# Values of four forgetting pairs in one projection, kept in DRAM, and the causal mask of the forgetting pairs on GpSimd

### What does this kernel compute?

```python
u = rmsnorm(h, pre_norm_g)
proj = u @ w_in            # cq, ckv, k_pe, z_mla, fq, fk, fv, f_logit, z_fox, gate_a, gate_b
o_mla = causal_block_attention(q_m, k_m, v_mla, MLA_SCALE)           # 16 heads, 96 wide, values 64
y_mla = (o_mla * silu(z_mla)) @ w_br_mla
cum = cumsum(log_sigmoid(f_logit + fox_forget_b))
o_fox = causal_block_attention(fq, fk, fv, FOX_SCALE, cum)           # logit[t,s] += cum[t] - cum[s]
y_fox = (o_fox * silu(z_fox)) @ w_br_fox
mixed = (sigmoid(gate_a) * y_mla + sigmoid(gate_b) * y_fox) @ w_out
h = h + rmsnorm(mixed, post_norm_g)
# causal_block_attention: s = where(key_pos <= query_pos, s, -inf); softmax(s) @ v
```

### What does the change do?

The values of the forgetting pairs are no longer projected pair by pair (for each block of 128 keys 8 matmuls of 128 columns, evicted to where the value matmuls read them). A new projection "w" takes one block of keys and the value weights of four pairs, 512 columns: 8 matmuls, one eviction into a small tile VS, and one DMA to a DRAM tensor Vd. There are 33 for pairs 0 to 3, which the plan places in MLA pairs 1 to 6, and 33 for pairs 4 to 7, placed in forgetting pairs 0 to 3. SyncE then loads each pair's values from Vd: the first class of nine blocks into one of two tiles during the pair before, the other three classes once the pair before is done. For forgetting pairs alone, the mask matmul is dropped; GpSimd writes zeros into the diagonal 128x128 of the exponentials with an affine select, and the value matmul waits for that; the groups with and without a diagonal block alternate; and the multiplication with the gate moves from GpSimd to VectorE.

```diff
-def score_groups(M):
+def score_groups(mla, M):
     ...
-    return groups
+    if mla:
+        return groups
+    plain, masked = [g for g in groups if not g[-1][3]], [g for g in groups if g[-1][3]]
+    out = []
+    while plain or masked:
+        out += plain[:1] + masked[:1]
+        plain, masked = plain[1:], masked[1:]
+    return out
+def selected(G):
+    return not G.mla and G.blocks[-1][3]
...
+V_FIRST = {pair: (0, 2, 3, pair % 2) for pair in range(1, 7)}
+V_SECOND = {0: (1, 3, 4, 2), 1: (1, 3, 4, 2), 2: (1, 3, 4, 2), 3: (1, 2, 0, 0)}
...
-        vs = [("v", mla, pair, c, b) for b in V_BLK[c]]
+        vs = [("v", mla, pair, c, b) for b in V_BLK[c]] if mla else []
...
+        n = (V_FIRST if heads[at][0] else V_SECOND).get(heads[at][1], (0, 0, 0, 0))[M]
+        for k in range(n):
+            items.insert((k + 1) * len(items) // (n + 1) + (k > 0), ("w", False, wide[0] // NB, wide[0], wide[0] % NB))
+            wide[0] += 1
...
                     plan.append(("score", G))
+                    if unmasked:
+                        plan.append(("mask", unmasked.pop(0)))
+                    if selected(G):
+                        unmasked.append(G)
                     if len(late) == 3:
                         plan.append(("value", late.pop(0)))
...
-            elif p.kind == "v":
-                j, cc = c // 8, c % 8
-                blk = p.i[0] + j
-                qt.wait_ge(wbig_in[2], (p.mla, p.pair))
-                t = te.matmul(out[:, j * 128:(j + 1) * 128], lhsT=uT[:, cc, blk * 128:(blk + 1) * 128], rhs=WBIG[2][:, cc, :],
-                              start=(cc == 0), stop=(cc == 7))
+            elif p.kind == "w":
+                qt.wait_ge(wv_in, (p.pair, 3))
+                t = te.matmul(out, lhsT=uT[:, c, p.i * 128:(p.i + 1) * 128], rhs=WV4[:, c, :], start=(c == 0), stop=(c == 7))
...
-                          start=True, stop=(not diag))
-            if diag:
+                          start=True, stop=(not diag or not G.mla))
+            if diag and G.mla:
                 t = te.matmul(ST[s][:, j, 0:128], lhsT=ident_bf[:, :], rhs=maskneg[:, :], start=False, stop=True)
...
-        qt.wait_ge(exp_done, G.n)
+        if selected(G):
+            qt.wait_ge(pool_done, ("mask", G.n))
+        else:
+            qt.wait_ge(exp_done, G.n)
...
+            else:
+                qt.wait_ge(v_in[key_class(blk)], (G.pair, 1))
...
+        if p.kind == "w":
+            if p.c >= 2:
+                qv.wait_ge(v_saved[p.c % 2], p.c - 2)
+            if p.pair == 1:
+                qv.wait_ge(values_done, score_end[True, 7, 3])
+            vector_copy(VS[p.pair][p.c % 2], out.rearrange("p (q n) -> p q n", q=4), ("proj", u))
+            return
...
+        if not G.mla:
+            tok = slice(G.M * 512, (G.M + 1) * 512)
+            qv.wait_ge(dve_done, ("norm",) + key)
+            qv.wait_ge(dve_done, sz[G.M])
+            ve.tensor_tensor(out=OGB[orow, G.pair, tok], in0=TMP[orow, :], in1=SZ[orow, tok], op=ALU.mult).then_inc(*dve_done.up(("og",) + key))
...
+    def pool_mask(G):
+        P = PT[G.n % 4][:, len(G.blocks) - 1, 0:128]
+        qg.wait_ge(exp_done, G.n)
+        ge.affine_select(out=P, in_=P, pattern=[[1, 128]], compare_op=ALU.is_ge, fill=0.0, base=0, channel_multiplier=-1).then_inc(*pool_done.up(("mask", G.n)))
+        qg.wait_ge(pool_done, ("mask", G.n))
...
+            elif what == "proj" and it.kind == "w":
+                qs.wait_ge(dve_done, ("proj", it.uses[0][0]))
+                se.dma_start(out=Vd[4 * it.pair:4 * it.pair + 4, :, it.i, :].rearrange("q p n -> p q n"), in_=VS[it.pair][it.c % 2]).then_inc(*v_saved[it.c % 2].up(it.c, 16))
...
+    def sync_values(pair, c):
+        b0, nb = (0, NB0) if c == 0 else (NB0 + 8 * (c - 1), 8)
+        tile, t0 = (values0(False, pair), 0) if c == 0 else (V1, b0 - NB0)
+        for h in range(2):
+            se.dma_start(out=tile[:, t0:t0 + nb, 128 * h:128 * h + 64], in_=Vd[pair, :, b0:b0 + nb, 64 * h:64 * h + 64]).then_inc(*v_in[c].up((pair, h), 16))
```

More of the change, by code:

```diff
@@ L112, in matmuls @@
 def matmuls(p):
+    if p.kind == "w":
+        return 8, 512
     if p.kind == "v":
@@ L205, in columns @@
         return out
+    wide = [0]
     heads = [(mla, pair) for mla in (True, False) for pair in range(8)]
@@ L209, in attention_plan @@
     late = []
+    unmasked = []
     for at, (mla, pair) in enumerate(heads):
@@ L212, in attention_plan @@
             items = items_of(at, M)
-            groups = score_groups(M)
+            groups = score_groups(mla, M)
             total, work = columns(items), 2 * sum(g[0][1] * len(g) for g in groups)
@@ L230, in attention_plan @@
             place(items, 1 << 30)
+    for G in unmasked:
+        plan.append(("mask", G))
     for G in late:
@@ L260, in build_program @@
     outd = dram("out", [NOWN, D], kind="ExternalOutput")
+    Vd = nc.dram_tensor("values", [8, 128, NB, 128], BF16, kind="Internal").ap()
     TKd = nc.dram_tensor("tk_rows", [128, T], BF16, kind="Internal").ap()
@@ L339, in build_program @@
     CSN = view(OGBf, 8192, [128, NOWN], F32)
+    WV4 = view(OGBf, 16384, [128, 8, 512], BF16)
+    VS = [[view(base, 30720 + i * 1024, [128, 4, 128], BF16) for i in range(2)] for base in (OGAf, OGBf)]
     ANGs = view(OGBf, 24576, [128, NB, 16], F32)
@@ L400, in build_program @@
     bias_in = [signal("bias_rows_in%d" % i) for i in range(2)]
+    wv_in = signal("wv_in")
+    v_saved = [signal("v_saved%d" % i) for i in range(2)]
+    v_in = [signal("v_in%d" % i) for i in range(4)]
     chw_in = [signal("chw_in%d" % i) for i in range(8)]
@@ L602, in tensor_value @@
         for j, (blk, n, off, diag) in enumerate(G.blocks):
-            for u in made[G.mla, G.pair, "v", key_class(blk)]:
-                qt.wait_ge(dve_done, ("proj", u))
+            if G.mla:
+                for u in made[G.mla, G.pair, "v", key_class(blk)]:
+                    qt.wait_ge(dve_done, ("proj", u))
+            else:
+                qt.wait_ge(v_in[key_class(blk)], (G.pair, 1))
             t = te.matmul(OP[G.slot_o][:, off:512], lhsT=value_block(G, blk), rhs=PT[G.n % 4][:, j, 0:n],
@@ L682, in tensor_program @@
         tensor_branch(0, freed)
-        qt.wait_ge(pool_done, ("og", False, 7, 1, 3))
+        qt.wait_ge(dve_done, ("og", False, 7, 1, 3))
         tensor_branch(1, freed)
@@ L901, in vector_proj @@
             if (p.i, 1) in sz:
-                qv.wait_ge(pool_done, sz[p.i, 1])
+                qv.wait_ge(*sz[p.i, 1])
             qv.wait_ge(act_done, ("tanh", u))
@@ L934, in vector_norm @@
         if ("tmp", G.head) in sz:
-            qv.wait_ge(pool_done, sz["tmp", G.head])
+            qv.wait_ge(*sz["tmp", G.head])
         ve.transpose(out=RT[drow, :], in_=OP[G.slot_o][drow, :]).then_inc(*dve_done.up(("rt0",) + key))
@@ L943, in vector_norm @@
         ve.tensor_tensor(out=TMP[orow, :], in0=OP[G.slot_o][orow, :], in1=RT[drow, :], op=ALU.mult).then_inc(*dve_done.up(("norm",) + key))
-        sz["tmp", G.head] = sz[G.M, G.head] = ("og",) + key
+        sz["tmp", G.head] = sz[G.M, G.head] = (pool_done if G.mla else dve_done, ("og",) + key)
+        if not G.mla:
[3 more added lines that the diff above has]
+            ve.tensor_tensor(out=OGB[orow, G.pair, tok], in0=TMP[orow, :], in1=SZ[orow, tok], op=ALU.mult).then_inc(*dve_done.up(("og",) + key))
     def vector_attention(sz):
@@ L1108, in pool_attention @@
         pool_weights(3, G_FQ, False, 0)
+        pool_value_weights(0)
         qg.wait_ge(pool_done, "tkones")
@@ L1117, in pool_attention @@
                     turn = pool_next_weights(it, turn)
+            elif what == "mask":
+                pool_mask(it)
             elif what == "value" and it.last:
@@ L1122, in pool_attention, with pool_value_weights @@
                     turn = None
-                pool_gated(it, sz[it.M])
+                if it.mla:
+                    pool_gated(it, sz[it.M])
+    def pool_value_weights(half):
+        qg.wait_ge(pe_done, ("cs", 3))
+        for k in range(4):
+            ge.dma_start(out=WV4[:, :, k * 128:(k + 1) * 128], in_=w_grp[G_FV + 4 * half + k, :, :].rearrange("p (c n) -> p c n", c=8)).then_inc(*wv_in.up((half, k), 16))
     def pool_next_weights(p, turn):
         used = p.uses[-1][0]
-        if p.mla and p.kind == "z":
+        if p.kind == "w":
+            if p.pair == 0:
+                qg.wait_ge(proj_done, used)
+                pool_value_weights(1)
+        elif p.mla and p.kind == "z":
             pool_weights(0, *((G_ZM, True, p.pair + 1) if p.pair < 7 else (G_ZF, False, 0)), used)
@@ L1133, in pool_next_weights @@
                 return p.pair + 2
-            pool_weights(p.pair - 5, (G_FK, G_FV)[p.pair - 6], False, 0, used)
+            if p.pair == 6:
+                pool_weights(1, G_FK, False, 0, used)
         elif not p.mla and p.pair < 7:
-            slot, first = {"z": (0, G_ZF), "k": (1, G_FK), "v": (2, G_FV), "q": (3, G_FQ)}[p.kind]
```

(62 more changed lines are left out.)

### What does the profiler show before the change?

The page is one execution under the profiler, slowest core; times in us unless marked ns, Lnnn a source line. Parts: engine busy times, 40 slices in busy tenths (PEclk is TensorE's granted clock), DMA queues, the critical chain, the costliest instruction groups (busy, mean ns, idle before and its releaser), DMA issues.

```text
span 2031.9 us, 35319 instructions; the slowest of 8 cores (2024.9 to 2031.9 us)
## 1 busy us (share of the span) xinstructions
PE 1908.5 (94%) x11787; PEld 977.1 (48%) x11787; DVE 962.8 (47%) x1666; ACT 1344.4 (66%) x1827; POOL 351.6 (17%) x441
## 2 busy tenths in 40 slices
PE   4779899999999999999999999999999999999997
PEld 3544444444444444555555555565555554444443
DVE  7876566565546656443434334343434342212226
ACT  4648688888888888767676767667676768311122
POOL 5841010111101111001010101010110111102434
PEclk9879899999999999999999999999999999999999
DMA  6610000000000000001010101000010101225234
GB/s 189 186 42 10 16 11 1 10 1 10 5 6 10 1 11 2 11 4 22 3 22 3 22 3 22 3 13 11 9 16 4 22 2 22 42 39 97 42 112 199
DMA packets 26735, 63.78 MB, mean 31 GB/s; under 512 B 3584, under 2 KB 8000, under 8 KB 26496
## 3 DMA queue, kind: packets, MB, share of 16 engines
q0 software_dynamic: 14896, 23.43, 7.7%
q1 hardware_dynamic: 11664, 38.09, 5.8%
HBM read 74.65 MB, written 9.19 MB: 41 GB/s over the span
## 4 chain that ended last, share of the span: by engine, by line
PE 83%; ACT 6%; DVE 5%; issue 4%; DMA 2%; POOL 1%; ACTq 0%; DVEq 0%; SPq 0%; POOLq 0%
PE ST L588 24%; PE OP L605 21%; PE PJ L560 6%; PE PJ L555 6%; PE PJ L539 5%; ACT ARENA L748 4%; PE ST L651 3%; PE ST L653 3%; PE PJ L564 3%; ACT FLr L748 1%; PE PJ L653 1%; PE OP L653 1%; PE OP L651 1%; PE PJ L651 1%; PE ST L591 1%
## 5 line engine op out<-in xcount | busy, mean ns | idle before, releaser
L748 ACT ACTIVATE ARENA<-ST 128x1024 bf16<-128x1024 f32 (+3 forms) x1056 | 897.7, 869 | 293.8 <-PE ST L588 188.3
L588 PE MATMUL ST<-ARENA 128*128 128x512 bf16 (+7 forms) x2112 | 572.6, 346 | 21.7 <-ACT FLr L748 7.6
L785 DVE CAST ARENA<-PJ 64x512 bf16<-64x512 f32 (+3 forms) x594 | 326.0, 567 | 440.5 <-PE PJ L555 137.3
L605 PE MATMUL OP<-ARENA 128*128 128x512 bf16 (+3 forms) x1584 | 428.1, 346 | 0.0
L748 ACT ACTIVATE FLr<-ST 128x1024 bf16<-128x1024 f32 (+3 forms) x352 | 305.5, 868 | 96.4 <-PE ST L588 54.1
L588 PEld LDWEIGHTS ST<-ARENA 128*128 128x128 bf16 (+1 forms) x2112 | 181.1, 98 | 251.9 <-issue 129.8
L605 PEld LDWEIGHTS OP<-ARENA 128*128 128x128 bf16 x1584 | 145.0, 97 | 141.7 <-issue 2.2
L1153 POOL TENSOR_TENSOR OGBf<-TMP,ARENA 64x512 bf16<-64x512 f32 x64 | 73.6, 1150 | 673.2 <-DVE TMP L943 673.2
L1153 POOL TENSOR_TENSOR OGAf<-TMP,ARENA 64x512 bf16<-64x512 f32 x64 | 73.6, 1150 | 574.8 <-DVE TMP L943 573.5
L560 PE MATMUL PJ<-WBIG,uT 128*128 128x128 bf16 x2112 | 150.3, 219 | 0.1
L560 PEld LDWEIGHTS PJ<-WBIG,uT 128*128 128x128 bf16 x2112 | 133.3, 97 | 33.8 <-issue 1.8
(11 more groups left out here) (205 smaller groups left out, 2002.5 us busy)
## 6 DMA issues: line engine op xcount, KB each, us to landing
OGAf<-xl SPq DMA_DIRECT2D x24, 512.0 KB, 4.9
WBIG<-w_grp POOLq DMA_DIRECT2D x48, 256.0 KB, 3.6
out<-ARENA SPq DMA_DIRECT2D x16, 512.0 KB, 2.7
uT<-xl SPq DMA_DIRECT2D x13, 512.0 KB, 11.1
ARENA<-xl SPq DMA_DIRECT2D x12, 512.0 KB, 4.9
WBIG<-w_bra POOLq DMA_DIRECT2D x8, 256.0 KB, 4.2
TKreg<-w_brf POOLq DMA_DIRECT2D x8, 256.0 KB, 4.2
TKreg<-w_grp POOLq DMA_DIRECT2D x8, 256.0 KB, 4.9
```

The source lines that it names most:

```text
L588: t = te.matmul(ST[s][:, j, 0:n], lhsT=key_block(G, blk)[0:rows, :], rhs=QX[G.head][0:rows, G.M * 512 + off:(G.M + 1) * 512], start=True, ...
L605: t = te.matmul(OP[G.slot_o][:, off:512], lhsT=value_block(G, blk), rhs=PT[G.n % 4][:, j, 0:n], start=(G.first and j == 0), stop=(G.last a ...
L748: ae.activation(out=PT[it.n % 4][:, 0:ng, 0:it.width], in_=ST[it.n % 2][:, 0:ng, 0:it.width], func=AF.Exp, scale=float(MLA_SCALE if it.mla ...
L785: ve.tensor_copy(out=out, in_=in_).then_inc(*dve_done.up(*event))
```

### How fast was the old version?

| what | value |
|---|---|
| time, median of 3 runs (lowest, highest) | 2103.74 us (2031.31, 2280.82) |
| the profiled execution's own time | 2032.94 us |
| its span (slowest of 8 cores; 2024.9 to 2031.9) | 2031.9 us |
| PE (TensorE matmul) busy | 1908.5 us, 94% |
| ACT (ScalarE) busy | 1344.4 us, 66% |
| DVE (VectorE) busy | 962.8 us, 47% |
| POOL (GpSimd) busy | 351.6 us, 17% |
| chain that ended last | PE 83%, ACT 6%, DVE 5%, issue 4%, DMA 2% |

### Did it help?

New time over old: 1.0074, so slower.

The changed kernel takes 2047.64 us (median of 4 runs, 2046.21 to 2049.22). Against the kernel before that is a ratio of 1.0074, 95% interval 1.0061 to 1.0087: about 15 us slower.

The account below looks back on a forecast made before the run. TensorE was taken to bound the kernel where the change acts. 2032 - 13 (masks) - 16 (MLA idle filled) + 9 (idle in late forgetting pairs) + 3 (select) = 2015 us; predicted 2014 us, between 1978 and 2056.

Parts of the forecast that it names:

- The wide matmuls save nothing: Value projections on TensorE: four 128-column matmuls equal one of 512 columns (0.22 us), so 116 us of projection stay 116 us.
- The moved work fills half the idle of the MLA pairs, 16 us: MLA pairs 1 to 6: 58 us of value projections move in; half of 31 us TensorE idle is filled, saving 16 us.
- Taking 58 us out of the late forgetting pairs leaves 17 us of idle, and alternating long and short groups halves it, to 9 us: Forgetting pairs 4 to 7: about 5% of 330 us, 17 us, becomes idle; interleaved short groups halve it, adding 9 us.
- 256 masks at 0.05 us, 13 us, less 3 us for values that wait for the select: Forgetting pairs: dropping 256 mask matmuls saves TensorE about 13 us; 3 us allowed for GpSimd's select between exp and value.
- The way to slower that was named: All 256 selects hold the value matmul up by 0.3 us, GpSimd serving them late behind weight loads: about 2090 us.
- The gating on VectorE lies off the path: The gating on VectorE, like the stores and loads, lies off the path; it has no term in the sum.

### Why was the prediction wrong?

The main cause, outright: with both losses mended the change gains 16 us (0.9919 of the time before, 2016.9 to 2018.1 us); as it stood it took 1.0074, so it lost 31 us in two places. One is where three added projections stand among the matmuls of the MLA pairs, the other the alternating order of long and short groups in the forgetting pairs. With the three projections moved from the set M = 3 to the set M = 1 of their pairs, the kernel took 0.9995 of the time before; with the old order of groups, 0.9993.

- **The wide matmuls save nothing: right.** Four of 128 columns (0.055 us each) were put equal to one of 512 (0.22). A run of three wide ones took 0.65 us, 0.217 each. The Trainium skill's page "TensorE: Matmul & The Clock Gate", in "Wait — 56ns, not 53.3ns?", gives 55.6 and 215.7 ns from start to start at the higher clock, and the trace agrees; its section "Back-to-back issue gap" gives 81 and 131 ns for real kernels, by which the wide form would have saved much, and no stretch here shows that.
- **The moved work fills half the idle of the MLA pairs, 16 us: the step that failed.** The 33 projections of 1.73 us, 57 us, made MLA pairs 1 to 6 55.0 us longer, so 2 us were hidden and not 16. In the twelve sets M = 1 and M = 2 it even held: 30 projections, 52 us, made these sets only 32 us longer (the sets M = 1 went from 14.6 to 16.5 us, the sets M = 2 from 27.0 to 30.5), so 20 us were hidden. But three more stood in the last sets of MLA pairs 1, 3 and 5, and these grew by 8.7, 7.2 and 7.3 us, 23 us for 5.2 us of work. The extra item pushed a query projection across the point where the first head ends. VectorE then normalized that head before it evicted the projection, TensorE waited 3.02 us for the bank, and the granted clock from 530 to 535 us was 0.68. Put last in the same sets, the same projections cost 12 us less; with them moved to the sets M = 1, some 17 us of the 57 were hidden, close to the 16 of the step. The idle time had been read as an average, room that any work could fill; what decides is what the added work stands in front of.
- **Taking 58 us out of the late forgetting pairs leaves 17 us of idle, and alternating long and short groups halves it, to 9 us: the second step that failed, wrong in sign.** The idle was put too high (at 5% of 330 us; these four pairs took 421 us, which by the same rule is 18): with only the value projections moved (masks as matmuls, groups in the old order), pairs 4 to 7 took 375.6 us against 421.0, 45 us less for 54 us of value matmuls that went away there (123 blocks, 8 matmuls of 0.055 us each), so 9 us came back as idle, without any alternation. That the sum has 9 us too is luck. Alternating long and short groups added 14 us to the forgetting pairs with the select, and 15 us with the mask as a matmul. There are two score buffers: a long group's scores wait for a long exp, and then ScalarE waits for them. In pairs 1 to 6, which became 10.8 us longer by the order, the waits of the scores for ScalarE went from 9.9 to 17.4 us. Another 4.4 us are scores of diagonal groups, which the alternation puts early in a set, waiting for VectorE to evict their keys.
- **256 masks at 0.05 us, 13 us, less 3 us for values that wait for the select: mis-sized.** With the old order the select instead of the matmul made the kernel 4 to 5 us faster. That includes 3 us that the first forgetting pair lost to a select that stood behind a gate in GpSimd's queue, so the 3 us were right, though as one event; the seven other forgetting pairs gained 6.4 us. Where the rest of the 13 went was not traced.
- **The way to slower that was named, each select holding up its value matmul by 0.3 us: did not happen.** The waits of TensorE have one wait for GpSimd in the whole run, 2.6 us. The loss came from elsewhere.
- **The gating on VectorE lies off the path: not quite.** In the wait of scores for keys at 1058.38 us the moved multiplication, 0.68 us, stands in VectorE's queue ahead of the eviction.

The predicted 2014 us is close to the kernel with both places mended: the work was counted rightly, its order was not read. The closeness is partly luck, by the 9 us and the masks above. What was not isolated: the gate's move to VectorE, which both GpSimd's selects and VectorE's queue feel, was part of all six runs.

### What carries over to other kernels?

When work is moved into idle time of an engine that runs in order, look at what it shifts: here one added projection made an eviction change places with a normalization, and cost 8 us instead of 2. Keep evictions that free a bank for TensorE ahead of long chains in VectorE's queue, above all where one head ends and the next begins; here that was worth some 12 us. Before mixing long and short groups that pass through two buffers between two engines, to even out the load, look at what each group waits for: here the mixing did the opposite and cost 15 us of 700, in part because groups that need the newest keys came earlier.

### What was unexpected of the hardware?

A wait of 3.02 us of TensorE was followed by some 3 us of matmuls that started 0.43 us apart instead of 0.22: the granted clock was 0.68 from 530 to 535 us, the mean of a part at 2.4 GHz and a part at 1.2 GHz, and 0.98 after that. The Trainium skill's page "TensorE: Matmul & The Clock Gate", in "Wait — 56ns, not 53.3ns?", gives 426.7 ns at 1.2 GHz, which agrees with the 0.43 us. Worked out from the starts between 531.64 and 535.49, ten matmuls took 3.85 us where 2.15 would have done, so the clock added some 1.7 us to a wait of 3; the window from 510 to 515 us, after a wait of 2.09 us that ended at 509.74, was at 1.00:

```profile
509.74 0.38 PE L585 MATMUL PJ<-WBIG,TKreg 128*128 128x128 bf16 x4 [2.09 <-DVE ARENA L826]
...
510.00:515.00 5.00, 5.00 (x28) 2.29 (x26) 1.40 (x6) 3.53 (x4) 0.26 (x1) 1.00 0.00 0
```
